# Squares of a norm added in pairs of tiles by VectorE: the norm sum takes four matmuls instead of eight

## The edit

The change adds an instruction between the squares and the sum. For every norm but three, VectorE adds the squares in pairs of tiles, in place: tiles 0 and 1 plus tiles 2 and 3, and tiles 4 and 5 plus 6 and 7, one instruction of 128 x 1024 bf16 for each half (128 x 256 for S). The sum then takes tiles 0, 1, 4 and 5, four matmuls instead of eight. The three norms that stay whole are F1A0 (the first), ZB1 and ZS (the last two); the memory's norm is not touched either. The rank of a pair addition is 1, like that of a side strand. The planner also gets a cost for a tensor_tensor with two bf16 inputs, half that of the others per element, and plans the whole program anew.

```
+WHOLE = ("F1A0", "ZB1", "ZS")
...
-        self.group(ps[:, 0:W], [(C.onesm[:], sq[:, c, 0:W]) for c in range(8)]).then_inc(*self.filled(slot, "sum", nid))
+        tiles = range(8) if nid in WHOLE else (0, 1, 4, 5)
+        self.group(ps[:, 0:W], [(C.onesm[:], sq[:, c, 0:W]) for c in tiles]).then_inc(*self.filled(slot, "sum", nid))
...
+    def pair(self, nid, b, sq, half, keys):
+
+        C, e, W = self.C, self.dve, WIDTH[b]
+        for k in keys:
+            e.wait_ge(*self.ev(*k))
+        lo = 4 * half
+        e.tensor_tensor(sq[:, lo:lo + 2, 0:W], sq[:, lo:lo + 2, 0:W], sq[:, lo + 2:lo + 4, 0:W], ALU.add).then_inc(*self.up("pair", "pair", nid, half))
...
     def tensor_tensor(self, out, a, b, op):
-        return self.vector(out)
+        if self.kind == POOL:
+            return self.spend(out.free_size() * 0.0027 + 0.1)
+        return self.vector(out, half=(a.dtype == BF16 and b.dtype == BF16))
...
             at_last[nid, g.eng] = ("sq", nid, c)
+            if c % 4 == 3 and nid not in WHOLE:
+                K.begin(paired(nid, b, sq, c // 4, [at_last[nid, x] for x in (ACT, DVE) if (nid, x) in at_last]), PAIR_RANK)
...
+    def paired(nid, b, sq, half, squared):
+        yield need(DVE, *squared)
+        E.pair(nid, b, sq, half, squared)
...
     def summed(nid, b, sq, kind="side"):
-        squared = [at_last[nid, x] for x in (ACT, DVE) if (nid, x) in at_last]
+        if nid in WHOLE:
+            squared = [at_last[nid, x] for x in (ACT, DVE) if (nid, x) in at_last]
+        else:
+            squared = [("pair", nid, 0), ("pair", nid, 1)]
```

More of the change, by code:

```diff
@@ L157, in allocate @@
     sems += ["const", "bd", "xp0", "xp1", "xp2", "xp3", "xinA1", "xinS", "xinB0", "xinB1", "memin", "histin", "kout", "vout0", "vout1", "vout2", "vout3",
-             "yout", "stout", "sout", "zero", "prep", "lamx", "lam", "sqa", "sqd", "ln", "rs", "h", "tanh", "hist", "cv", "cvb", "keep", "psum", "dl",
+             "yout", "stout", "sout", "zero", "prep", "lamx", "lam", "sqa", "sqd", "pair", "ln", "rs", "h", "tanh", "hist", "cv", "cvb", "keep", "psum", "dl",
              "decay", "tb", "clip", "mult", "scan", "state", "y", "max", "pn", "kb", "kst", "part"]
@@ L250, in square_v, with pair @@
     def square_v(self, nid, b, c, sq, keys): pass
+    def pair(self, nid, b, sq, half, keys): pass
     def norm_apply(self, nid, gi, b, dst, rs, part, fr): pass
@@ L1468, in squares @@
             at_last[nid, g.eng] = ("sq", nid, c)
+            if c % 4 == 3 and nid not in WHOLE:
+                K.begin(paired(nid, b, sq, c // 4, [at_last[nid, x] for x in (ACT, DVE) if (nid, x) in at_last]), PAIR_RANK)
     at_last = {}
+    PAIR_RANK = (1,)
+    def paired(nid, b, sq, half, squared):
+        yield need(DVE, *squared)
+        E.pair(nid, b, sq, half, squared)
     def summed(nid, b, sq, kind="side"):
-        squared = [at_last[nid, x] for x in (ACT, DVE) if (nid, x) in at_last]
+        if nid in WHOLE:
+            squared = [at_last[nid, x] for x in (ACT, DVE) if (nid, x) in at_last]
+        else:
+            squared = [("pair", nid, 0), ("pair", nid, 1)]
         g = yield need(PE, *squared, banks=(kind, 1))
```

## What the kernel has to compute

```
def rmsnorm(x, g):
    var = mean(x * x, axis=-1)
    return x * rsqrt(var + EPS) * g

x = x + 0.5 * swiglu(rmsnorm(x, ffn1_norm))            # d = 1024, d_ff = 2816
h = rmsnorm(x, mix_norm) @ w_in                        # u_lru | gate | u_pool
x = x + concat(rglru(conv(u_lru)) * gelu(gate), pool_mixer(u_pool)) @ w_out
x = x + cross_attend(rmsnorm(x, xattn_norm), mem_k, mem_v)   # 4 heads, 256 memory tokens
x = x + 0.5 * swiglu(rmsnorm(x, ffn2_norm))
y = rmsnorm(x, final_norm)
```

## The kernel as it stood

| | us |
|---|---|
| time, median of 3 runs | 1426.83 (1426.32 to 1429.49) |
| time of the profiled execution | 1427.61 |
| its span on the slowest core (core 0) | 1426.1 |
| spans of the 8 cores | 1408.3 to 1426.1 |
| TensorE busy | 1363.3 (96%) |
| VectorE busy | 824.7 (58%) |
| ScalarE busy | 501.4 (35%) |
| GpSimd busy | 143.3 (10%) |

### One profiled run, no edit

One profiled execution on the slowest core, in us unless ns is written; L12 is line 12 of the kernel. 1 busy time (PEld: TensorE's weight loads), 2 busy tenths in 40 slices (PEclk: granted clock), 3 DMA queues, 4 the chain that ended last, 5 costly groups with the idle time before them and its releaser, 6 DMA issues.

```text
span 1426.1 us, 23944 instructions; the slowest of 8 cores (1408.3 to 1426.1 us)
## 1 busy us (share of the span) xinstructions
PE 1363.3 (96%) x7756; PEld 670.8 (47%) x7756; DVE 824.7 (58%) x1538; ACT 501.4 (35%) x939; POOL 143.3 (10%) x303
## 2 busy tenths in 40 slices
PE   3979999998999999999999999999999999999996
PEld 1445555544445444454444444444444455555553
DVE  3634454486855677556778557576564774444446
ACT  3411140125534256254438343174254241011123
POOL 1010100001010010101011110111111100000000
PEclk9999999999999999999999999999999999999998
DMA  9479734308555474656487895987989894333303
GB/s 213 94 155 218 134 54 76 66 14 144 94 103 90 74 119 82 104 91 112 85 141 129 129 171 100 162 135 117 158 143 178 146 214 78 64 67 65 66 12 133
DMA packets 44327, 161.61 MB, mean 113 GB/s; under 512 B 5296, under 2 KB 7344, under 8 KB 42672
## 3 DMA queue, kind: packets, MB, share of 16 engines
q0 software_dynamic: 38448, 137.77, 57.6%
q1 hardware_dynamic: 5760, 22.30, 4.7%
HBM read 286.14 MB, written 11.67 MB: 209 GB/s over the span
## 4 chain that ended last, share of the span: by engine, by line
PE 86%; DMA 10%; issue 1%; DVE 1%; ACT 1%; POOL 0%; SPq 0%; DVEq 0%; ACTq 0%; POOLq 0%
PE psb L307 82%; PE psb L426 3%; DMA slab<-win 2%; DMA slab<-wo 2%; DMA slab<-cv 1%; DMA slab<-wk 1%; DMA slab<-wq 1%; DMA slab<-wout 1%; DMA xT<-x 1%; DMA slab<-ck 1%; DVE hF L773 1%; PE psb L458 1%; DMA R<-mem 0%; DVE xT L773 0%; PE psb L492 0%
## 5 line engine op out<-in xcount | busy, mean ns | idle before, releaser
L307 PE MATMUL psb<-hF,slab 128*128 128x512 bf16 (+1 forms) x3520 | 666.8, 348 | 4.1 <-DVE hF L773 4.1
L307 PEld LDWEIGHTS psb<-hF,slab 128*128 128x128 bf16 x3520 | 313.9, 98 | 333.7 <-issue 13.1
L307 PE MATMUL psb<-a,slab 128*128 128x512 bf16 (+1 forms) x1760 | 330.8, 347 | 1.5 <-DVE a L748 1.5
L527 ACT ACTIVATE sgt<-psb 128x512 f32<-128x512 f32 (+1 forms) x220 | 116.8, 532 | 503.9 <-PE psb L307 492.1
L740 DVE SCALAR_TENSOR_TENSOR sgt<-sgt,psb 128x512 f32<-128x512 f32 (+1 forms) x220 | 133.0, 607 | 195.3 <-ACT sgt L527 194.9
L307 PEld LDWEIGHTS psb<-a,slab 128*128 128x128 bf16 x1760 | 157.0, 98 | 163.9 <-issue 2.8
L756 DVE SCALAR_TENSOR_TENSOR xT<-psb,xT 128x512 f32<-128x512 f32 (+1 forms) x240 | 143.1, 609 | 125.4 <-PE psb L307 124.5
L748 DVE TENSOR_TENSOR a<-sgt,psb 128x512 bf16<-128x512 f32 (+1 forms) x220 | 132.3, 607 | 68.0 <-PE psb L307 55.8
L307 PE MATMUL psb<-hM,slab 128*128 128x512 bf16 x640 | 143.7, 382 | 6.6 <-DMA slab<-win 3.5
L533 ACT ACTIVATE hM<-xT 128x512 bf16<-128x512 f32 (+1 forms) x118 | 67.4, 603 | 102.0 <-DVE xT L956 46.8
L307 PEld LDWEIGHTS psb<-hM,slab 128*128 128x128 bf16 x640 | 62.4, 98 | 83.7 <-issue 11.8
(11 more groups left out here) (159 smaller groups left out, 957.2 us busy)
## 6 DMA issues: line engine op xcount, KB each, us to landing
slab<-f1gu POOLq DMA_DIRECT2D x44, 512.0 KB, 6.1
slab<-f2gu POOLq DMA_DIRECT2D x44, 512.0 KB, 6.9
slab<-win POOLq DMA_DIRECT2D x30, 512.0 KB, 6.7
slab<-wout POOLq DMA_DIRECT2D x20, 512.0 KB, 6.4
slab<-wq POOLq DMA_DIRECT2D x20, 512.0 KB, 6.4
slab<-wo POOLq DMA_DIRECT2D x20, 512.0 KB, 7.1
slab<-ck POOLq DMA_DIRECT2D x16, 512.0 KB, 8.9
slab<-cv POOLq DMA_DIRECT2D x16, 512.0 KB, 8.3
```

The costliest lines, as they stand in the source:

```text
L307: ins = self.pe.matmul(out, l, r, start=(i == 0), stop=(i == len(pairs) - 1))
L527: e.activation(C.sgt[i][:, 0:W], C.psb[slot[0]][:, 0:W], AF.Tanh, scale=0.5).then_inc(*self.up("tanh", "t", F, t, fl, b))
```

## On the chip

The edit saved 0.92% of the run time.

| | us |
|---|---|
| time before, median in the same comparison | 1427.1 |
| time of the changed kernel, median | 1416.05 |
| ratio | 0.9908, 95% interval 0.9895 to 0.9922 |
| profiled execution, its span (core 4) | 1414.7, 1413.0 |

By the ratio the change gains 13.1 us (1427.1 x 0.0092; by the interval 11.1 to 15.0). The ratio leaves out executions in which one half of the chip ran slower, the medians do not; over the executions that the ratio uses they are 1426.96 and 1414.7 us. Measured twice more on other chips, the changed kernel stood at 0.9912 (0.9893 to 0.9931) and 0.9919 (0.9905 to 0.9933). The forecast was a gain of 12.2 us, a time of 1414.6 us.

A forecast was written before the change was run, and what follows sets the result against it. TensorE was taken to set the kernel, except in short places where a slab load does. 1427.6 - 16.4 - 1.7 + 3.7 + 1.5 + 0.7 = 1415.4, with that execution 0.8 above the median: 1414.6 us, range 1408 to 1422.

The forecast's parts named there:

- Removed: In the norm sums on TensorE: four matmuls fewer in 18 prompt norms and four of S, 16.4 us less.
- Added: On VectorE: 36 additions of 1024 elements at 0.69 us and 8 of 256, 27 us in all.
- What hides it: Between last square and norm's sum: at least twelve feed-forward matmuls, 2.6 us, cover the additions; at 1.22 us each, 1 to 2 us lost.
- Memory's sum: At the start: more matmuls stand ahead of the memory norm's sum, so its 1.71 us wait goes, gaining 1.7 us.
- MA0: At this norm: its sum stands 42 matmuls later, so the fourth `win` slab's wait covers 17 matmuls less, costing 3.7 us.
- Hidden under slab loads: From 350 to 1110 us: 12% lies under slab loads that set the chain, so 1.5 us of the saving is lost.
- The end: At the program's end: ZB0's sum stands seven matmuls later and VectorE's closing products do not quite follow, costing 0.7 us.
- The sum: Whole kernel: all gains and costs added to the profiled execution's 1427.6 us give 1415.4, so 1414.6 us at the median.
- Waits more: Wherever sums come later: three or four more waits of 1.5 us, TensorE's clock possibly falling to 1.2 GHz, about 1420; chance 0.19.
- everything arrives: Whole plan: waits on slabs may be shorter by as much as MA0 costs, about 1410 us; chance 0.14.
- slower: At the sample group's end: it falls out of its cover and late cache loads add 16.8 us, 1431; chance 0.05.

The follow-up runs named there:

- MA0 first: The changed kernel with only the two additions of norm MA0 at rank 0 instead of 1; 0.9889 and 0.9886 of the time before.

## Afterwards

### Why the prediction was right, and where it was not

The time, 1416.05 us, stands 1.4 us above the forecast, and the median of the executions that the ratio uses, 1414.7, 0.1 above it. That closeness is in part luck, as the terms below were missed by up to a microsecond in both directions. Step by step:

**Removed.** 88 matmuls are gone, at the forecast price: four of 512 columns less are 1.89 - 1.03 = 0.86 us, 0.215 each. 16.4 us stands. TensorE's busy time on core 0 fell by 14.4 us; the lower clock behind MA0 takes some back (below, 1.6 us on core 4).

**Added.** 0.683 us an addition for 0.69. By the Trainium skill, "VectorE: DVE Perf Modes", section "The perf-mode tier table", where a tensor_tensor on bf16 tiles in SBUF goes at two elements a cycle, the estimate was 691 ns; the trace agrees, with 683. VectorE was busy 21 us longer, on another core, and not 27: the additions took 26.4, and 3.5 of the difference are five squares of 0.69 us that the plan gave to ScalarE (VectorE wrote 11 of 512 columns into `yM` before, now 6), which the prediction did not see.

**What hides it.** The step held in what it was worth: no sum has a wait of its own in the changed kernel, and the late starts come to 0.5 us. But the runs show that it holds because of the plan and by little. In the old order the same additions take back 8.6 us; doubled in the new one, 6.3. The prediction had a cover of at least 2.6 us with room to spare, and 1 to 2 us for an addition of 1.22 us; but in five sums the addition ends last, and at 1.37 us and a second hand-over it was 6.3, so this margin was judged too wide.

**Memory's sum.** Forecast: a wait of 1.71 us goes. In the first profile no core has it any more. The term took core 0 for all: over the eight cores of before the wait is 1.1 us on the mean, two have none. In each of the two later profiles of the changed kernel four cores still wait, 0.5 to 2.2 us. The term is rather 0.5 to 1.1.

**MA0.** 3.7 us were forecast. The stretch around it grew by 1.8 us on the mean of the cores (127.1 to 128.9) though two norms in it lost 1.73, so 3.5 us, and MA0 first brings 2.8 us back there. The size was nearly right, the way partly wrong: the prediction had the loss as a longer share of the wait for the slab, 3 us with the products fitting in front. The wait was 1.80 us on core 4, and the lower clock ahead of it took the rest: 10.79 - 9.22 = 1.6 us on 42 matmuls. The prediction named this clock only in a rival.

**Hidden under slab loads.** 1.5 us were forecast. Slab waits grew by 0.5 us on the mean in the first profile; in the two others of the changed kernel they stand 2.6 and 2.2 us above the one profile of before, in the old order without additions 4.0. The forecast lies inside that spread. The step treated the share of the chain as a constant of the kernel; that the order decides it would fit these figures but is not shown, since the kernel before has a profile on one chip only.

**The end.** 0.7 us. VectorE ended 6.1 us behind TensorE's last sum before (1422.5 against 1416.4) and 7.2 after (1409.4 against 1402.2): 1.1, and the same on every core.

**The sum.** Over the mean of the cores: -16.4, waits +2.4, and from core 4 the lower clock +1.6 and the end +1.1 make -11.3, where the mean span fell 10.4 in these two profiles, and 11.6 and 10.9 over the executions on the two other chips. 0.9 us stays unexplained in the profiles. Their slowest core gained 13.1, since the distance of the slowest from the mean was 9.0 us in the one and 6.3 in the other; over the changed kernel's other executions of that comparison it was 6.5 to 9.5, so this part of the gain is in part chance. Why the cores stand apart as they do was not tried. The prediction added up a single core's terms and had no term for this.

**The rivals.** GpSimd's issues stayed at 529 ns for 530, with additions beside them: nothing was held up. By the Trainium skill, "SBUF — State Buffer", section "Who interferes with whom", tensor_tensor has no two-port mode that would block GpSimd; the trace agrees, with these 529 ns. "Waits more" and "everything arrives" lie within what the change did at different places. The rival "slower" did not come here, and came at twice its price when a third addition changed the plan again.

### What to carry to other kernels

When an operation is inserted between a producer and a consumer of an engine that is always busy, its price is decided by where the consumer stands in the order. Work out the two together: order alone and work alone were each worth nothing here that could be told, both were worth 12 to 13 us. And where a planner lays everything anew, look first at the place with the least cover: additions of 0.7 us each changed the plan so that one place cost 30 us more.

### What the runs showed of the hardware

TensorE's granted clock fell to 1.2 GHz behind MA0 in the changed kernel (core 4: 0.93 and 0.73 of full in the two stretches of 10 us, and 0.50 in the stretch below), after TensorE had waited 2.15 us and then worked two matmuls to each product.

```profile
320.00:322.00 2.00, 1.58 (x4) 0.14 (x2) 2.00 (x5) 0.00 (x0) 0.00 (x0) 0.50 1.09 166
```

With MA0 first, where it waited twice, 1.07 and 0.73 us, the clock stayed up on six of eight cores in the profile shown and on seven in the other. In the kernel with two matmuls in 22 norms it was 0.50 from 1170 to 1190 us, while TensorE was busy 7.0 of 20 us.

An addition of two bf16 tiles of 1024 elements takes as long on VectorE (683 ns) as a tensor_tensor with an fp32 input of 512 elements (687).
